# One staging queue for the weights of all four layers of an encoder trunk

### What does this kernel compute?

```
for l in range(4):
    h = rms_norm(x, norm_g[l])
    qA, kA, vA, zA, uB, vB, zB, qM, zM, g_logits = split(h @ w_in[l])
    yA = attention(rope(norm(qA)), rope(norm(kA)), vA) * silu(zA)   # 8 q heads, 2 kv heads, all 4096 keys
    yB = spatial_gating(uB, vB, w_s[l]) * silu(zB)                  # chunks of 128 positions
    yM = cross_attention(qM, rms_norm(mem) @ w_mem_kv[l]) * silu(zM)
    merged = sum over branches n of sigmoid(g_logits[n]) * (y_n @ w_br[l, n])
    x = x + merged @ w_out[l]
return rms_norm(x, final_g)
```

### What does the change do?

The four lists become one queue of 144 + 3 x 164 = 636 pieces that is made once. A step that finds layer l's pieces done goes on with those of layer l+1, whatever phase it is called from. The flushes and the reopening of a list at each layer go.

```diff
-        stg = {"l": None, "i": 0, "pieces": []}
+        stg = {"q": [], "i": 0}
 ...
         def stage_step(use_dve=False):
-            l = stg["l"]
-            if l is None:
-                return
+            q = stg["q"]
             i = stg["i"]
-            pcs = stg["pieces"]
-            n = len(pcs)
+            n = len(q)
             if i >= n + 2:
-                stg["l"] = None
                 return
             if i < n:
-                DMA(st_sfl[i % 2], sf[i % 2].t[:], wflat_d[l, :, pcs[i] * PIECE2:(pcs[i] + 1) * PIECE2], w=[sf[i % 2]])
+                l, pc = q[i]
+                DMA(st_sfl[i % 2], sf[i % 2].t[:], wflat_d[l, :, pc * PIECE2:(pc + 1) * PIECE2], w=[sf[i % 2]])
             j = i - 1
             if 0 <= j < n:
                 ce = DVE if (use_dve and j % 2 == 1) else POOL
                 OP(ce, lambda e: e.tensor_copy(out=sbf[j % 2].t[:], in_=sf[j % 2].t[:]), r=[sf[j % 2]], w=[sbf[j % 2]])
             k = i - 2
             if 0 <= k < n:
-                S.dma(SP, st_sfs[k % 2], wbf_d[l, :, pcs[k] * PIECE2:(pcs[k] + 1) * PIECE2], sbf[k % 2].t[:],
+                l, pc = q[k]
+                S.dma(SP, st_sfs[k % 2], wbf_d[l, :, pc * PIECE2:(pc + 1) * PIECE2], sbf[k % 2].t[:],
                       reads=[sbf[k % 2].b], writes=[wbfB[l][k % 2]])
-                stg_done[l].add(pcs[k])
+                stg_done[l].add(pc)
             stg["i"] += 1
 ...
-        stage_begin(0, [k for k in range(NP2) if k not in up_set])
+        stg["q"] = [(0, k) for k in range(NP2) if k not in up_set] + [(l_, k) for l_ in range(1, L) for k in range(NP2)]
 ...
             xr_ctr = [0]
-            stage_flush()
-            if l + 1 < L:
-                stage_begin(l + 1)
 ...
-                if s_ == NST - 1:
-                    stage_flush()
```

More of the change, by code:

```diff
@@ L425, in stage_need @@
             while any(k not in stg_done[l] for k in need):
-                assert stg["l"] == l, ("staging for layer not active", l, stg["l"])
+                assert stg["i"] < len(stg["q"]) + 2, ("staging queue exhausted", l, off)
                 stage_step()
[L429 to L432, removed]
         def stage_step(use_dve=False):
-            l = stg["l"]
-            if l is None:
-                return
+            q = stg["q"]
             i = stg["i"]
-            pcs = stg["pieces"]
-            n = len(pcs)
+            n = len(q)
             if i >= n + 2:
-                stg["l"] = None
                 return
             if i < n:
-                DMA(st_sfl[i % 2], sf[i % 2].t[:], wflat_d[l, :, pcs[i] * PIECE2:(pcs[i] + 1) * PIECE2], w=[sf[i % 2]])
+                l, pc = q[i]
+                DMA(st_sfl[i % 2], sf[i % 2].t[:], wflat_d[l, :, pc * PIECE2:(pc + 1) * PIECE2], w=[sf[i % 2]])
             j = i - 1
@@ L451, in stage_step @@
             if 0 <= k < n:
-                S.dma(SP, st_sfs[k % 2], wbf_d[l, :, pcs[k] * PIECE2:(pcs[k] + 1) * PIECE2], sbf[k % 2].t[:],
+                l, pc = q[k]
+                S.dma(SP, st_sfs[k % 2], wbf_d[l, :, pc * PIECE2:(pc + 1) * PIECE2], sbf[k % 2].t[:],
                       reads=[sbf[k % 2].b], writes=[wbfB[l][k % 2]])
-                stg_done[l].add(pcs[k])
+                stg_done[l].add(pc)
             stg["i"] += 1
-        def stage_flush():
-            while stg["l"] is not None:
-                stage_step()
         up_set = set()
```

### What does the profiler show before the change?

One profiled execution on the slowest core, in us unless ns is written; L12 is line 12 of the kernel. 1 busy time (PEld: TensorE's weight loads), 2 busy tenths in 40 slices (PEclk: granted clock), 3 DMA queues, 4 the chain that ended last, 5 costly groups with the idle time before them and its releaser, 6 DMA issues.

```text
span 11986.8 us, 150189 instructions; the slowest of 8 cores (11959.5 to 11986.8 us)
## 1 busy us (share of the span) xinstructions
PE 8502.6 (71%) x47840; PEld 3389.0 (28%) x48260; DVE 4645.5 (39%) x5212; ACT 5736.2 (48%) x8870; POOL 1116.2 (9%) x1061
## 2 busy tenths in 40 slices
PE   0277777777657778777756777777775777777774
PEld 0222333333233323222332333333223222222331
DVE  0243344444344334433443344443334334433443
ACT  1155554545424555555525545455551555555452
POOL 1111111100011111100001111110000000000000
PEclk9689999999879999999978999999996999999997
DMA  6533333322223333321232333332113221112224
GB/s 200 164 97 111 117 123 116 115 85 81 73 96 118 122 116 105 110 77 72 81 121 83 117 119 120 116 123 88 68 62 114 73 75 62 69 69 77 85 81 152
DMA packets 359615, 1214.43 MB, mean 101 GB/s; under 512 B 41920, under 2 KB 123456, under 8 KB 287552
## 3 DMA queue, kind: packets, MB, share of 16 engines
q1 hardware_dynamic: 358848, 1204.79, 30.3%
HBM read 1034.76 MB, written 169.87 MB: 100 GB/s over the span
## 4 chain that ended last, share of the span: by engine, by line
PE 38%; ACT 23%; DVE 16%; DMA 9%; issue 8%; POOL 4%; SPq 1%; ACTq 1%; DVEq 0%; POOLq 0%
ACT sb_PTt L844 20%; PE psum L852 10%; PE psum L909 10%; PE psum L914 5%; PE psum L839 4%; DVE sb_tg L828 4%; PE psum L704 4%; DMA sb_xr<-xres 3%; ACT sb_junk L725 2%; DMA wbf<-sb_sbf 2%; POOL sb_rq L731 1%; PE psum L651 1%; DVE sb_tg L860 1%; DVE sb_xr L946 1%; POOL sb_uT L777 1%
## 5 line engine op out<-in xcount | busy, mean ns | idle before, releaser
L844 ACT ACTIVATE sb_PTt<-psum 128x1024 bf16<-128x1024 f32 x4096 | 4047.6, 1022 | 930.8 <-PE psum L839 864.5
L852 PE MATMUL psum<-sb_PTt,sb_Vaug 64*128 64x512 bf16 x16384 | 2685.5, 396 | 1224.8 <-ACT sb_PTt L844 814.6
L839 PE MATMUL psum<-sb_QT,sb_KT 64*128 64x512 bf16 x8192 | 1750.7, 396 | 149.9 <-DVE sb_tg L829 149.9
L704 PE MATMUL psum<-sb_hT,sb_wsl 128*128 128x512 bf16 x4960 | 1239.2, 408 | 498.6 <-DMA sb_wsl<-wbf 313.8
L858 DVE COPY sb_tg<-psum 128x512 f32<-128x512 f32 x256 | 164.9, 686 | 3678.9 <-PE psum L852 3678.9
L852 PEld LDWEIGHTS psum<-sb_PTt,sb_Vaug 64*128 64x128 bf16 x16384 | 630.7, 95 | 3232.8 <-issue 3219.7
L909 PE MATMUL psum<-sb_hT,sb_wms 128*128 128x512 bf16 x5932 | 1469.0, 387 | 42.9 <-DVE sb_tg L858 28.7
L911 ACT ACTIVATE sb_tg<-psum 128x512 f32<-128x512 f32 x768 | 451.7, 597 | 1902.4 <-PE psum L909 1415.4
L704 PEld LDWEIGHTS psum<-sb_hT,sb_wsl 128*128 128x128 bf16 x5120 | 522.3, 104 | 1196.2 <-issue 706.9
L909 PEld LDWEIGHTS psum<-sb_hT,sb_wms 128*128 128x128 bf16 x6144 | 606.0, 100 | 761.6 <-issue 94.7
L839 PEld LDWEIGHTS psum<-sb_QT,sb_KT 64*128 64x128 bf16 x8192 | 492.0, 98 | 640.3 <-issue 255.7
(11 more groups left out here) (116 smaller groups left out, 7383.7 us busy)
## 6 DMA issues: line engine op xcount, KB each, us to landing
sb_wsl<-wbf SPq DMA_DIRECT2D x296, 1024.0 KB, 5.7
sb_wms<-wbf SPq DMA_DIRECT2D x256, 1152.0 KB, 5.9
sb_sf<-wflat SPq DMA_DIRECT2D x636, 256.0 KB, 3.2
sb_xin<-xres SPq DMA_DIRECT2D x224, 512.0 KB, 4.5
wbf<-sb_sbf SPq DMA_DIRECT2D x636, 128.0 KB, 3.2
xres<-sb_xr SPq DMA_DIRECT2D x128, 512.0 KB, 2.9
sb_xin<-x SPq DMA_DIRECT2D x96, 512.0 KB, 5.1
sb_xr<-xres SPq DMA_DIRECT2D x96, 512.0 KB, 4.9
```

The source lines that it names most:

```text
L704: OP(PE, lambda e: e.matmul(bank(b), lhsT=wv4[:, blk, k, :], rhs=hTc.t[:, k, :], start=(k == 0), stop=(k == 7)), r=[ws, hTc], w=[pbank[b]] ...
L839: OP(PE, lambda e: e.matmul(bank(bb), lhsT=KT.t[pr, kt * 128:(kt + 1) * 128], rhs=QT.t[pr, :, sub * 128:(sub + 1) * 128], start=True, stop ...
L844: OP(ACT, lambda e: e.activation(out=PT[p].t[:], in_=psum[:, p * 1024:(p + 1) * 1024], func=AF.Exp, scale=0.125), r=[pbank[2 * p], pbank[2 ...
L852: OP(PE, lambda e: e.matmul(bank(bb), lhsT=Vaug.t[pr, kt, kv, :], rhs=PT[p].t[pr, kv * 512:(kv + 1) * 512], start=(kt == 0), stop=(kt == N ...
```

### What were the times without the change?

| | |
|---|---|
| time, median of 3 runs | 12281.57 us (11987.9 to 12652.42) |
| time of the profiled execution | 11987.9 us |
| span of its slowest core | 11986.8 us (8 cores: 11959.5 to 11986.8) |
| busy: PE, DVE, ACT, POOL | 71%, 39%, 48%, 9% |
| casts on POOL for staging | 589 x 619 ns |
| loads of pieces, stores of pieces | 636 x 256 KB, 636 x 128 KB |

### What happened to the run time?

Change in run time: +1.7%.

| | before | after |
|---|---|---|
| time, median of 14 runs | 12409.85 us (11979.91 to 12721.32) | 12647.09 us (12174.22 to 12838.4) |
| ratio after to before, 95% interval | | 1.0172 (1.0141 to 1.0203) |
| span of cores 0 to 3, profiled execution | 11959.5 to 11985.9 us | 12122.1 to 12152.9 us |

The change makes the kernel 1.7% slower; between the medians of cores 0 to 3 in the two profiled executions it is 1.4% (12137.2 against 11969.1 us).

What follows compares the result with a forecast made beforehand. Attention was taken as bound by exponentials and matmuls, staged K/V halves by pieces ahead of tile loads in SP's queue. Three halves at 60, 64 and 56 us, 180 us in sum, on 11987.9 us gave 12165 us, range 12100 to 12270.

Steps and rivals of the forecast that it cites:

- A piece in attention is free, so nothing is given back there.: Attention superblocks: 328.5 us with 32 staging steps, 329.2 us without, so taking staging out gives nothing back.
- The count behind this step: 46 pieces enter layer 0's second half, 96 layer 1's pass; 142 leave layers 1 and 2's attention, less 92 taken earlier.
- The price of each half: 60, 64 and 56 us, 180 us in sum.: Layer 0's second and layer 1's two K/V halves pay for early pieces; 48 pieces cost 64.5 us in a first half.
- The opposite outcome: Pieces hide behind rotary work and layer 1 tile loads, layer 2's attention runs a per cent quicker; time near 11980 us.
- Tile loads stand behind the pieces in the SP queue.: K/V passes: the SP queue goes in order, so tile loads wait behind pieces; 48 pieces cost 64.5 us.
- Two buffers set the pace.: K/V passes: pieces go through the in-order SP queue with two buffers, tile loads behind them; 48 pieces cost 64.5 us.
- From the profiled execution's 11987.9 us I predict 12165 us, with a range from 12100 to 12270.: Whole kernel: 1.5% slower than one profiled execution; within 2% 0.80, slower by over 2% 0.17, faster by over 2% 0.03.

### Why was the prediction right in its cause and size, and wrong in its absolute time?

The main cause: the single queue puts 142 pieces of weight staging into three halves of the K/V passes of layers 0 and 1, which were free of staging before, and each such half then runs at the pace of the staging loop, 137 to 146 us instead of 75 to 90 us. The three grew by 56.4, 61.9 and 58.0 us, 176.3 us in all, while the core's span grew by 167.0 us. With those pieces put back into attention and the single queue kept, the halves fell back to 89.7, 75.0 and 89.4 us and the median span of cores 0 to 3 to 11950.6 us, against 11969.1 us before the change and 12137.2 us with it.

- **A piece in attention is free, so nothing is given back there.** Right. A superblock with 32 staging steps and one without were 328.5 and 329.2 us apart from their next before the change, 330.1 and 328.4 us after it. With the 142 pieces put back into attention those with staging took 328.1 us. Layer 2's attention lost all its 164 pieces and took 2297.4 us from its first superblock to its eighth, against 2300.2 us. The count behind this step was loosely put: the attention of layers 1 and 2 lost 235 casts and that of layer 0 gained 92, and only the net, 143, comes near 142; no price hangs on it.
- **The price of each half: 60, 64 and 56 us, 180 us in sum.** Right to 4 us in each term (56.4, 61.9, 58.0). It came from one comparison inside the trace before: layer 0's first half K/V pass, with 48 pieces, against layer 1's first, with none, 64.5 us apart. The two values for second halves were picked between 51 and 64.5 us without a row that chose them, so that they came so close is in part luck. The forecast ratio, 12165 / 11987.9 = 1.0148, lies in the measured interval of 1.0141 to 1.0203, and faster was given a chance of only 0.03.
- **The opposite outcome: pieces hide behind the rotary work, and layer 2's emptied attention runs a per cent quicker.** Didn't happen. Second halves, with some 30 us of rotary work, paid 56.4 and 58.0 us, hardly less than the 61.9 us of a first half, and layer 2's attention was 0.1% quicker.
- **Tile loads stand behind the pieces in the SP queue.** Right for the kernel as it is: SP waited 73.4 us for casts and loads of pieces in a staged half, where it waited for tile buffers before. It left out a second tie behind the first. The key norm's power, which ends a half, stands behind the half's casts in POOL's order. In the changed kernel that adds 0.1 to 2.7 us, but with the tile loads moved to ACT's queue the power's input was ready 18 to 35 us before the power, and a staged half still took 138 us.
- **Two buffers set the pace.** Right in the main. Store landing, cast and next store make a hop of 6.0 us for somewhat more than two pieces. With four buffers and the same bytes the price fell from 176.3 us to 37.7 + 39.3 + 39.2 = 116.2 us, so the bytes alone don't set it. With half the bytes in each early piece and two buffers it fell to 125.6 us, so they have a part. How the rest divides between latency, bytes and the order of POOL and SP stays open.
- **"From the profiled execution's 11987.9 us I predict 12165 us, with a range from 12100 to 12270."** This is the step that failed: the base of the sum. I used a single execution, the lowest of three, though their median stood at 12281.57 us and the highest at 12652.42 us. The median of 14 was 12409.85 us before, 422 us above that base, and 12647.09 us after. The sum had no term for the granted clock. In the two executions on either side of the median after the change, cores 0 to 3 took 12130 to 12157 us at a clock of 0.893 to 0.896, inside the range, and cores 4 to 7 took 12564 to 12674 us at 0.815 to 0.825. The fastest execution after, 12174.22 us, is 9 us from the forecast, but as a range for the median, 12100 to 12270 took in none of the spread that was known. What lowers the clock of one die in one execution and not in the next isn't shown by any run.

### What carries over to other kernels?

Work that is hidden in one phase has a price in another, and the same trace often holds both: look for a stretch that already does it beside one that doesn't, and multiply. Filling "empty" slots is cheap only if the work that is put in takes less time than the phase takes anyway: with one step for each tile instead of three a piece cost 0.46 us instead of 1.24. Before spreading a job over more slots, check that its early end buys anything: here no list was ever late, since each layer's casts had ended some superblocks before that layer began (in the kernel before, core 3, the last cast for layer 1 started at 2360 us and the load of that layer's first tile at 3287 us).

### What I hadn't expected of the hardware

- Halving a transfer's bytes shortened it by only a fifth: loads went from 3.6 to 2.9 us (256 to 128 KB) and stores from 3.5 to 2.8 us (128 to 64 KB).
- The granted clock of TensorE fell from 0.67 to 0.59 in a staged half in which PE did the same 257 matmuls in the same 36 us of busy time over 138 instead of 76 us. It cost little here: PE's busy time rose from 35.60 to 36.54 us, and PE was idle for the rest of the half.
- Tile loads issued by ACT made even a half without pieces slower, 104.8 against 89 us, although ACT was busy for only some 15 us of it; it waited 87.1 us for PE.
